# Gates and branch products with 512 tokens as the moving side, modulation products folded on GpSimd, and another order of the diff projections

**Profiler page.** The page is one execution under the profiler, slowest core; times in us unless marked ns, Lnnn a source line. Parts: engine busy times, 40 slices in busy tenths (PEclk is TensorE's granted clock), DMA queues, the critical chain, the costliest instruction groups (busy, mean ns, idle before and its releaser), DMA issues.

```text
span 2268.1 us, 23904 instructions
## 1 busy us (share of the span) xinstructions
PE 1982.6 (87%) x8169; PEld 1227.1 (54%) x8169; DVE 1368.8 (60%) x3081; ACT 601.7 (27%) x1439; POOL 832.8 (37%) x586
## 2 busy tenths in 40 slices
PE   5999989999989899989988988887878887887777
PEld 3888878888879898544433333333333333333332
DVE  4422135455548442776877777767767767777766
ACT  4211123333333311332212122222121222221233
POOL 0422223113113231344544434434434444444452
PEclk8999999999989999999999998999999999998999
DMA  7111121221212123699999999999999999999997
GB/s 306 56 56 56 47 93 66 84 104 71 75 56 75 56 97 129 245 412 382 397 421 422 421 421 421 421 410 419 421 407 403 420 412 421 419 408 411 418 422 309
DMA packets 87892, 628.85 MB, mean 277 GB/s; under 512 B 9872, under 2 KB 11760, under 8 KB 13680
## 3 DMA queue, kind: packets, MB, share of 16 engines
q0 software_dynamic: 73728, 536.90, 57.4%
q1 hardware_dynamic: 14064, 90.71, 10.5%
HBM read 625.48 MB, written 2.10 MB: 277 GB/s over the span
## 4 chain that ended last, share of the span: by engine, by line
PE 50%; DMA 32%; DVE 12%; ACT 2%; issue 2%; DVEq 1%; SPq 0%; POOL 0%; ACTq 0%; POOLq 0%
PE ps L807 12%; DMA work<-in_peer_uv,wring 12%; DMA region_ab<-in_peer_uv,wring 9%; PE ps L439 8%; PE ps L441 8%; PE ps L440 8%; DMA wring<-in_peer_uv,wring 6%; PE ps L432 5%; DMA region_u<-in_peer_uv,wring 3%; PE ps L751 2%; PE ps L587 2%; DVE work L1571 1%; DVE region_ab L1571 1%; PE ps L783 1%; DMA region_u<-in_w_mod 1%
## 5 line engine op out<-in xcount | busy, mean ns | idle before, releaser
L1655 POOL DMA_INDIRECT work<-in_peer_uv,wring x188 | 221.7, 1179 | 326.3 <-PE ps L807 257.5
L1655 POOL DMA_INDIRECT region_ab<-in_peer_uv,wring x186 | 220.6, 1186 | 249.1 <-PE ps L807 231.6
L1571 DVE CUSTOM_DVE_ANT_0 work<-work,region_z 128x1024 f32<-128x1024 f32 x188 | 227.7, 1225 | 111.0 <-DMA work<-in_peer_uv,wring 104.2
L1571 DVE CUSTOM_DVE_ANT_0 region_ab<-region_ab,region_z 128x1024 f32<-128x1024 f32 x186 | 225.3, 1225 | 111.9 <-DMA region_ab<-in_peer_uv,wring 105.2
L807 PE MATMUL ps<-work,wring 128*128 128x512 f32 x380 | 195.2, 660 | 51.7 <-ACT wring L839 51.7
L839 ACT ACTIVATE wring<-wring 128x4 f32<-128x4 f32 (+3 forms) x163 | 33.8, 207 | 730.6 <-DVE wring L1571 730.3
L807 PE MATMUL ps<-region_ab,wring 128*128 128x512 f32 x364 | 185.8, 658 | 46.7 <-ACT wring L839 46.7
L807 PE MATMUL ps<-region_ab,tables 128*128 128x512 f32 x380 | 177.0, 607 | 21.1 <-ACT tables L839 21.1
L807 PE MATMUL ps<-work,tables 128*128 128x512 f32 x372 | 171.9, 603 | 25.8 <-ACT tables L839 25.7
L807 PEld LDWEIGHTS ps<-work,wring 128*128 128x128 f32 x380 | 77.9, 210 | 162.0 <-issue 123.4
L439 PE MATMUL ps<-w_slots,u_hi 128*128 128x256 f32 (+1 forms) x416 | 144.9, 348 | 17.1 <-DVE w_slots L1249 8.3
(11 more groups left out here) (255 smaller groups left out, 3976.4 us busy)
## 6 DMA issues: line engine op xcount, KB each, us to landing
region_z<-in_w_mod SPq DMA_DIRECT2D x16, 1024.0 KB, 4.9
wring<-in_w_ret SPq DMA_DIRECT2D x8, 1024.0 KB, 7.4
region_ab<-in_w_branch SPq DMA_DIRECT2D x8, 1024.0 KB, 4.8
wring<-in_w_q SPq DMA_DIRECT2D x8, 1024.0 KB, 9.3
region_z<-in_w_gate SPq DMA_DIRECT2D x7, 1024.0 KB, 4.8
wring<-in_w_diff SPq DMA_DIRECT2D x4, 1536.0 KB, 8.0
tables<-in_w_diff SPq DMA_DIRECT2D x4, 1536.0 KB, 7.9
wring<-in_w_mod SPq DMA_DIRECT2D x2, 2048.0 KB, 14.7
```

The lines of the kernel that those rows point to most:

```text
L1571: dve.tensor_tensor_reduce(rows, rows, f_sb[:, t, :], 1.0, 0.0, ALU.mult, ALU.add, dots[:, b, e:e + 1]).then_inc(s("dots_done"), 1)
L1655: pool.indirect_dma_start(out=slot[i % NSLOTS], out_offset=None, in_=peer_uv[:, :], in_offset=bass.IndirectOffsetOnAxis(ap=idxs[:, n % NT, ...
```

**Starting point.**

- time, median of 3 runs (range): 2267.88 us (2266.96 to 2268.37)
- the profiled execution: its time, its span: 2269.87 us, 2268.1 us
- TensorE (PE) busy: 1982.6 us, 87% of the span
- VectorE (DVE), ScalarE (ACT), GpSimd (POOL) busy: 1368.8, 601.7, 832.8 us
- chain that ended last, by engine: PE 50%, DMA 32%, DVE 12%, ACT 2%
- diff stage, two heads: 88.0 us
- end of the last diff head to the start of the output projection: 679.4 to 790 us (gates, norms, transposes), 790 to 890.4 us (branches, transposes of the result)

**Reference program.**

```python
sh_a, sc_a, ga_a, sh_f, sc_f, ga_f = modulation(c, w_mod[l], b_mod[l])     # silu(c) @ w_mod + b_mod, six pieces
u = modulate(rmsnorm(x, pre_mix_g[l]), sh_a, sc_a)
rq, rk, rv, rg, dq, dk, dv, gr, gd = split_cols(u @ w_in[l])
...
p_ret = retention_out(yr, rg, ret_gn_g[l], w_br_ret[l], x.dtype)           # (silu(rg) * norm(y)) @ w_br_ret
...
p_diff = diff_out(diff_attention_blocks(qd, k_all, v_all, lam), diff_gn_g[l], lam_init, w_br_diff[l], x.dtype)
mix = (jax.nn.sigmoid(gr) * p_ret + jax.nn.sigmoid(gd) * p_diff) @ w_out[l]
x = x + ga_a * rmsnorm(mix, post_mix_g[l])
f = modulate(rmsnorm(x, pre_ffn_g[l]), sh_f, sc_f)
x = x + ga_f * rmsnorm(peer_ffn(f, peer_w_q[l], peer_sub_keys[l], peer_u[l], peer_v[l]), post_ffn_g[l])
```

**Change tried.** The gates and the branches get the form in which 128 weight columns are the stationary side and 512 tokens the moving side, so that the result comes out with channels as rows: 16 chunks each instead of 32 pieces of 256 columns. The merged result needs no transposes after it, and the output projection starts on its blocks as they come. The differential branch is projected first; transposes of the branch tiles move between the gate chunks, and the products that spread four modulation rows over the partitions move from the gates into the chunks of the second branch. In the diff stage the modulation products leave TensorE: GpSimd multiplies 128x2048 weights by the input's column values, adds halves three times (1024, 512 and 256 elements), and a product with ones sums the partitions. GpSimd does this in turn with the weight splits, and the fifth and sixth projections of a head are put together in the fourth step. Buffers, loads and semaphores follow.

```diff
@@ -82,8 +82,8 @@
 
 
 
-FILL = ((("p", 0), ("p", 1), ("t", 0)), (("t", 1), ("p", 2), ("m", 0)),
-        (("t", 2), ("p", 3), ("p", 4), ("t", 3)), (("t", 4), ("p", 5), ("m", 1)))
+FILL = ((("p", 0), ("p", 1), ("t", 0)), (("t", 1), ("p", 2)),
+        (("t", 2), ("p", 3)), (("p", 4), ("t", 3), ("p", 5), ("t", 4)))
 
 
 TOPKS = [(((1, 0), (1, 1)), ((1, 2), (1, 3)), (), ()), (((2, 0), (2, 1)), ((2, 2), (2, 3)), (), ()),
...
-    branch_raw = [ks(region_y[:, b * GW:(b + 1) * GW]) for b in range(2)]
     TW = KT * T
-    branch_hi = [ks(half_of("z_hi", "region_u", 0, TW)[:, :]), ks(half_of("on_hi", "wring", 0, TW)[:, :])]
-    branch_lo = [ks(half_of("z_lo", "region_z", 0, TW)[:, :]), ks(half_of("on_lo", "region_ab", TW, TW)[:, :])]
+    branch_hi = [ks(half_of("on_hi", "region_o", 0, TW)[:, :]), ks(half_of("z_hi", "region_ab", 0, TW)[:, :])]
+    branch_lo = [ks(half_of("on_lo", "tables", 0, TW)[:, :]), ks(half_of("z_lo", "region_ab", TW, TW)[:, :])]
+    turned = [ks(tables[:, 0:TW]), ks(region_y[:, TW:2 * TW])]
...
@@ -446,6 +447,17 @@
             for k in range(KT):
                 g = k % 4
                 last = pe.matmul(out_bank[32 * g:32 * (g + 1), cols], csil[:, k, :], rhs(k), start=(k < 4), stop=(k >= 4))
+            return last
+
+        def chunk_product(out_ap, c, hi, lo, src, first=0, end=KT, between=None):
+
+            cols = slice(c * P, (c + 1) * P)
+            for k in range(first, end):
+                pe.matmul(out_ap, hi[:, k, cols], src[0][:, k, 0:T], start=(k == 0), stop=False)
+                pe.matmul(out_ap, hi[:, k, cols], src[1][:, k, 0:T], start=False, stop=False)
+                last = pe.matmul(out_ap, lo[:, k, cols], src[0][:, k, 0:T], start=False, stop=(k == KT - 1))
+                if between is not None and k == KT // 2 - 1:
+                    between()
             return last
...
@@ -558,27 +568,20 @@
                 last = pe.transpose(ps[:, 6 + t % 2, a * P:(a + 1) * P], rot[:, t % 2, a * P:(a + 1) * P], ident)
             last.then_inc(s("d_turned"), 1)
 
-        def mod(h, u):
-
-            pe.wait_ge(s("mod_w"), 32 * h + 16 * u + 16)
-            pe.wait_ge(s("d_tfree"), 6 * h + 3 * u + 4)
-            vector_product(ps[:, 7 - u, :], slice(0, G1), lambda k: mod_w[:, k, :])\
-                .then_inc(s("mod_used"), 1)
-
         def turn_mod(h):
-            pe.wait_ge(s("d_row"), 2 * h + 3)
+
+            pe.wait_ge(s("mod_rows"), h + 1)
             for j in range(4):
-                pe.matmul(modps[:, bass.ds(h * 4 + 16 + j, 1), :].rearrange("p c j -> p (c j)"),
-                          mod_row[:, j * P:(j + 1) * P], of_group, start=True, stop=True)
+                last = pe.matmul(modps[:, bass.ds(h * 4 + 16 + j, 1), :].rearrange("p c j -> p (c j)"),
+                                 mod_row[:, j * P:(j + 1) * P], ones[:, 0:2], start=True, stop=True)
+            last.then_inc(s("mod_turned"), 1)
 
         def fill(h, b, step):
             for kind, u in FILL[step]:
                 if kind == "p":
                     project(h, b, u)
-                elif kind == "t":
+                else:
                     turn_d(h, u)
-                else:
-                    mod(h, u)
...
-        def gate_first(t):
+        def gate_first(c, half):
 
             pe.wait_ge(s("gate_split"), 1)
-            pe.wait_ge(s("d_row"), 2 * DH + 1)
             pe.wait_ge(s("d_tfree"), 6 * DH + 2)
-            slot_product(ps[:, 6 + t // 2, (t % 2) * G1:(t % 2 + 1) * G1], t, 0).then_inc(s("g_proj"), 1)
+            last = chunk_product(ps[:, 6 + c, :], c, slots[0][2], slots[0][1], (u_hi, u_lo),
+                                 half * KT // 2, (half + 1) * KT // 2)
+            if half == 1:
+                last.then_inc(s("g_proj"), 1)
...
+        TURNS = {6: 0, 7: 2, 10: 4, 11: 6}
+        for g in range(2, 2 * KT):
+            n, c = g // 2, g % 2
+            if c == 0:
+                pe.wait_ge(s("gate_split"), n + 1)
+            pe.wait_ge(s("g_free"), max(4, g + 1))
+            turns = TURNS.get(g)
+            chunk_product(ps[:, g % 4, :], c, gate1_hi if n == 1 else slots[n % 2][2], slots[n % 2][1], (u_hi, u_lo),
+                          between=None if turns is None else lambda: turn_branch(turns)).then_inc(s("g_proj"), 1)
+            if turns is not None:
+                turn_branch(turns + 1)
+
+        for i in range(2 * KT):
+            n, c, of = i // 2, i % 2, i // KT
+            if c == 0:
+                pe.wait_ge(s("br_split"), n + 1)
+            if i % KT == 0:
+                pe.wait_ge(s("branch_split"), NT * (of + 1))
+            if i < 4:
+                pe.wait_ge(s("g_free"), 4 + 2 * KT - 3 + i)
+            else:
+                pe.wait_ge(s("br_free"), i - 3)
+            chunk_product(ps[:, i % 4, :], c, slots[n % 2][2], slots[n % 2][1], (branch_hi[of], branch_lo[of]),
+                          between=None if of == 0 else lambda: row_half(i - KT)).then_inc(s("br_proj"), 1)
...
+        def sigmoids(n):
+
+            for g in (2 * n, 2 * n + 1):
+                act.wait_ge(s("g_proj"), g + 1)
+                do(gate[:, g, :], ps[:, 6 + g if g < 2 else g % 4, :], ACT.Sigmoid).then_inc(s("g_free"), 1)
...
+        def branch_tiles_hi(of):
+
+            act.wait_ge(s("branch_turned"), NT * (of + 1))
+            for n in range(NT * of, NT * of + NT):
+                tile = slice(n % NT * P, (n % NT + 1) * P)
+                act.wait_ge(s("branch_copied"), n + 1)
+                do(branch_hi[of][:, :, tile], turned[of][:, :, tile]).then_inc(s("branch_hi"), 1)
+
...
-                        if b == 1:
-                            g0 = gate[:, bass.ds(n, 1), t, cols].rearrange("p o c -> p (o c)")
-                            dve.wait_ge(s("br_free"), done + 8)
-                            tt(g0, g0, g, ALU.add).then_inc(s("m_ready"), 1)
+
+        norm_y(0)
+        norm_y(1)
+        for n in range(NT):
+            branch_copy(n)
+        norm_y(2)
+        norm_y(3)
...
+            branch_copy(n)
+        for n in range(NT, 2 * NT):
+            branch_low(n)
+
+        for i in range(2 * KT):
+            of, j = i // KT, i % KT
+            if of == 1:
+                for k in range(4):
+                    n = 4 * j + k
+                    if n >= 4:
+                        dve.wait_ge(s("row_mm"), n - 3)
+                    ts(row_diag[:, k, :], ident, colv[:, n // 8, n % 8:n % 8 + 1], None, ALU.mult).then_inc(s("diag8"), 1)
+            dve.wait_ge(s("br_proj"), i + 1)
+            g = gate[:, (KT if of == 0 else 0) + j, :]
+            tt(g, ps[:, i % 4, :], g, ALU.mult).then_inc(s("br_free"), 1)
+            if of == 1:
+                dve.wait_ge(s("br_free"), i + 1)
...
@@ -1681,10 +1669,38 @@
             for j in range(3):
                 ret_split(h, j)
 
-        with pool.Fori(0, DH // 2) as i:
-            for b in range(2):
-                pool.wait_ge(s(f"diff_w_{b}"), 16 * (i + 1))
-                split(in_halves(d_raw[b]), d_hi[b], in_halves(d_lo[b]), "diff_split")
+        def diff_split(i, b):
+
+            pool.wait_ge(s(f"diff_w_{b}"), 16 * (i + 1))
+            split(in_halves(d_raw[b]), d_hi[b], in_halves(d_lo[b]), "diff_split")
+
+        def mod_rows(h):
+
+            for u in range(2):
+                pool.wait_ge(s("mod_w"), 32 * h + 16 * u + 16)
+                pool.tensor_tensor(mod_w, mod_w, csil[:, :, 0:1].to_broadcast([P, KT, G1]), ALU.mult)
+                pool.drain()
+                pool.tensor_tensor(mod_w[:, 0:4, :], mod_w[:, 0:4, :], mod_w[:, 4:8, :], ALU.add)
+                pool.drain()
+                pool.tensor_tensor(mod_w[:, 0:2, :], mod_w[:, 0:2, :], mod_w[:, 2:4, :], ALU.add)
+                pool.drain()
+                if u == 0:
+                    pool.wait_ge(s("mod_turned"), h + 1)
+                pool.tensor_tensor(mod_row[:, u * G1:(u + 1) * G1], mod_w[:, 0, :], mod_w[:, 1, :], ALU.add)\
+                    .then_inc(s("mod_used"), 1)
+            pool.drain()
+            pool.sem_inc(s("mod_rows"), 1)
+
+        pool.sem_inc(s("mod_turned"), 1)
+        diff_split(0, 0)
+        with pool.Fori(0, DH // 2 - 1) as i:
+            mod_rows(2 * i)
+            diff_split(i, 1)
+            mod_rows(2 * i + 1)
+            diff_split(i + 1, 0)
+        mod_rows(DH - 2)
+        diff_split(DH // 2 - 1, 1)
+        mod_rows(DH - 1)
 
         for b, hi in enumerate((slots[0][2], gate1_hi)):
```

More of the change, by code:

```diff
@@ L195, in build @@
     sg_sb = region_y[:, NT * D:].rearrange("p (t n) -> p t n", t=NT)
-    onT = region_y[:, NT * D:].rearrange("p (k t) -> p k t", k=KT)
     x_in = region_y[:, 0:NTA * D].rearrange("p (t n) -> p t n", t=NTA)
@@ L200, in build @@
     sigmoid = [region_o[:, b * D:(b + 1) * D] for b in range(2)]
-    zT = region_z[:, :].rearrange("p (k t) -> p k t", k=KT)
     f_sb = region_z[:, :].rearrange("p (t n) -> p t n", t=NT)
-    gate = work[:, :].rearrange("p (n t c) -> p n t c", n=4, t=NT)
```

(125 more changed lines are left out.)

**Effect.** The edit cost 1.2% of the run time.

| | before | after |
|---|---|---|
| time, median | 2267.42 us | 2293.56 us |
| ratio after to before, 95% interval | | 1.0117 (1.01 to 1.0135) |
| span of the profiled execution | 2268.1 us | 2290.6 us |
| start of the batch-norm sums, which follow the last softmax of the diff stage on VectorE | 673.82 us | 721.03 us |
| start of the output projection | 890.41 us | 916.84 us |

The account below looks back on a forecast made before the run. The prediction took TensorE to bound the stretch that the change touches. It summed 2268 - 22 (gates and branches) + 13 (projection order) + 14 (folds) = 2273 us, range 2250 to 2288.

Parts of the forecast that it names:

- The term for the folds on GpSimd: Diff stage: folds on GpSimd, about 17 us per head, hold VectorE's softmax and rotations; 2 us lost per head, 14 us.
- the one instance in the kernel before: A VectorE operation on two SBUF operands, started during a 4.61 us GpSimd subtraction, took 5.20 us, ending 1.1 us after it.
- The order of the projections: Diff stage: fifth and sixth projections together add 4 us of waits per head against 2 us saved; 13 us over seven heads.
- The 5.1 us of chain: VectorE in the diff stage, from the softmax's first maximum at 541.82 us to the copy at 546.92 us, taken as the fifth's.
- Gates and branches: After the diff stage up to the first output product: 512-column products and fewer transposes, 188 us for 211, 22 us gained.

**Why the prediction was wrong.**

The forecast was 2273 us with a range of 2250 to 2288; the kernel took 2293.56 us, 1.0117 of before. The term for the folds on GpSimd failed, and that the direction came out was luck: with the 14 us forecast for them and the other two terms as measured below, the kernel would have been 4 us faster than before.

**Main cause.** With the change GpSimd makes the modulation values that TensorE made before: it multiplies weights by the input's column values and adds the halves (the folds). These put long GpSimd instructions beside the softmax of the diff stage (eight heads of differential attention, each in four steps, one per tile of query tokens), and each holds back a VectorE instruction that has several operands in the on-chip buffer (SBUF) until it is through. With the folds' product and two larger adds left out and everything else as changed, the kernel took 2248.45 us instead of 2293.56, so they cost 45 us. With the same folds, and GpSimd's split of the next head's weights into high part and remainder, cut into instructions of 256 and 384 elements, it took 2249.97 us, with all arithmetic there: it is the length of a GpSimd instruction that costs, not its work. A head took 44.0 us before (half of two), 49 and 51 us in the two heads read after, and 44.9 with short instructions.

**The step that failed: the folds' price of 2 us per head, 14 us in all.** It measured 45 us. The prediction counted 17 us of GpSimd work per head and put 2 us on it without a working; it did not place that work beside the softmax. The trace shows meetings that recur. TensorE's product with the folded rows, early in a head, sets GpSimd free (550.87 us in the head read); the next weights load, and from 556.89 us to 585.4 us GpSimd works with hardly a gap: second fold, rounding and split of the next head's weights, first fold of the next head. In six of the eight heads this meets VectorE's joining of the two probability tables of a query tile in the second step (4.38 us for 1.02 in the head read), and in four the small factor that the joining needs in the fourth (3.25 us for 0.22). TensorE waits 2.53 us behind the one, and 3.39 us behind the other before it can project the last of the next head's six token tiles (the sixth projection). The split is part of this: without the folds it ran at 485.5 to 492.4 us in a head that began at 475.8, ahead of the fourth step, and its hold on the factor (3.25 us) cost TensorE 0.96 us; behind the folds it reaches into the fourth step. With short folds and a long split the kernel took 2282.55 us and the sixth projection waited 5.97 us, longer than in the kernel after. The way the hold works had been read rightly from the one instance in the kernel before (5.20 us beside a 4.61 us subtraction); what was missing was to lay GpSimd's run of a whole head beside VectorE's.

**The order of the projections, forecast at 13 us: 4 us of new waits per head against 2 us saved by the products that leave TensorE.** It measured 7.2 us: with the diff stage wholly as before the kernel took 2241.25 us, with the new order, no products on TensorE and no folds 2248.45. The mechanism was right: the sixth projection waits for the bank that ScalarE frees behind VectorE's copy of the fifth, and that copy stands behind the softmax. Both sizes were off by half. The order alone costs 14.0 us (2248.45 against 2234.45 with the order of before), 2 us per head, of which 1.36 us are the wait before the sixth projection; and the products' departure gives back 6.8 us (2234.45 against 2241.25), 1 us per head. The 5.1 us of chain that the forecast of the wait leaned on end, in the kernel before, at the copy of the sixth projection (the fifth's stands at 539.46 us); after the change the fifth's copy has that place. With long folds the order costs more, 22 us (2293.56 against 2271.53): with the order of before, the two heads read had no wait before the sixth projection, where the kernel after has 3.39 us. So the price of the folds hangs on the order too, 37 us with that of before (2271.53 against 2234.45).

**Gates and branches, forecast at 22 us gained.** This held: 21 us up to the output projection in the kernel after (190.2 us for 211.0), and 25.5 us on the whole with the diff stage as before (2241.25 against 2266.78), as about 4 us, which the forecast did not have, come behind that stretch. A 512-column product took 0.23 us here, as in the retention stage. The three terms add up, 2266.8 - 25.5 + 7.2 + 45.1 = 2293.6 us, as each is the difference of two of these kernels. Two slips of 1 us in the forecast cancel: 211 less 188 is 23 us, not 22, and 2 us over seven heads are 14, not 13.

**The clock.** It wasn't in the forecast and plays a small part. In the head from 551.50 us the granted clock was at its lower level (1.2 GHz) for some 3 us of the sixth projection, behind its wait of 3.39 us: 256-column products started 213 ns apart instead of 120, and the projection took 4.6 us. In the head from 400.24 us the same wait left the clock at 1.00, and the projection took 3.1 us. The two heads took 51.0 and 49.3 us, so even at the full clock 5 of the 7 us were lost.

On the hold itself, the Trainium skill (SBUF — State Buffer, section "Who interferes with whom") says that a VectorE instruction with two inputs in SBUF contends with a GpSimd instruction that reads SBUF, and that the shared port pair is an exclusive lock; the second to issue then waits for the first. The traces agree: 4.38 us for 1.02 when the GpSimd product had started 0.06 us earlier, and 1.70 us when the GpSimd instructions were short.

The Trainium skill (Perfetto Trace Analysis, section "Optimizing Scalar/DVE Operations") warns that moving work between VectorE and GpSimd might not help, since they share a read port, and says of ScalarE and VectorE that breaking up instructions may let work finish sooner where they cause bubbles on other engines. Here the work came from TensorE, and VectorE's chain paid for it with 45 us; and it was GpSimd's instructions whose cutting, folds and split, regained 44 us.

What stays open: the times with the order of before and long folds spread over 23 us, and heads of one execution took 45.1 and 50.0 us. The one trace of that kernel shows different meetings of GpSimd's work and the softmax in these heads; what decides between them, and whether the slower executions have more of the long heads, was not shown.

**What to carry to other kernels.**

Before work goes to an idle GpSimd, look for VectorE instructions with several on-chip operands on the critical chain, and lay GpSimd's whole in-order run beside them: a run that is started by a step of the loop can meet the same instructions in most rounds, so the price of a meeting is what is left of the GpSimd instruction met, less the slack behind it, and not an average over the busy share. If it has to go there, cut all that GpSimd does in that stretch, the old work too, into instructions as short as the chain's slack; here cutting the new work alone regained 11 us of 45, cutting the old as well 44. And an engine that frees a buffer only behind a long chain makes the second of two adjacent uses wait, so spread them over steps.

**What the runs showed of the hardware.**

- Which VectorE instructions are held: in the kernel after, the small factor of the softmax, the joining of the probability tables and the last add of the rotation, whose tensors all lie in SBUF, reached 3.37, 4.44 and 2.74 us, with medians of 0.22, 1.02 and 0.43 us. The row maxima from PSUM (0.94 to 0.96 us in 64) and the products of PSUM with a table in SBUF (0.42 to 0.43 us in 48) were never held, nor was the reciprocal of one SBUF operand: it took 0.17 us beside the GpSimd product that held the factor right behind it.
- Even an instruction on one element per partition (the factor) waits to the end of the GpSimd instruction: 3.25 us beside a 3.62 us product that had started 0.39 us earlier.
- VectorE gets in between two GpSimd instructions that follow each other without a gap, here for one instruction: with short folds and a long split, in six heads, the factor ended as the first of two subtractions ended, and the joining behind it waited out the second (1.94 and 4.10 us).
